# Pairs of heads in two bank sets, the second scale's row summed by VectorE, output tiles regrouped

## The chip, the cores and the metric

One core of a Trainium2 chip runs the whole kernel. Its engines are TensorE (PE: matrix products and transposes into PSUM; PEld is its weight load), VectorE (DVE), ScalarE (ACT), GpSimd (POOL) and SyncE (SP), which issues nearly all DMAs. Each engine works through its own queue in order and waits on semaphores. The metric is device microseconds of one execution; lower is better.

## The reference

One layer of a hybrid decoder for 256 tokens of width 1024, in float32. Six modulation rows (shift, scale and gate, twice) are silu(c) times a matrix of 1024 x 6144.

```
xn   = rmsnorm(x, norm1_g) * (1 + sc1) + sh1
q, k, v, ca, cg = split(xn @ w_in)            # 8 heads of 64; 512 convolution channels
q, k = rmsnorm of each head
s    = q k^T / 8 + rel_bias[bucket(distance)], masked to the past
y_attn = softmax(s) v                         # with 256 tokens one block: plain causal attention
a    = ca * sigmoid(cg); a = causal_dwconv(a, 31 taps)
a    = silu(group_norm(a, 8 groups))
x    = x + g1 * (concat(y_attn, a) @ w_out)
xn2  = rmsnorm(x, norm2_g) * (1 + sc2) + sh2  # sc2 is the second scale
h    = causal_dwconv(xn2 @ w_up, 3 taps); u, g = split(h)
out  = x + g2 * ((silu(g) * u) @ w_down)
```

## The kernel before

Weights come from memory as a stream of slots of 128 x 2048 floats (1 MB) into a ring of six raw buffers. SyncE issues the loads in the order of `LOADS`, and each waits until the buffer's last content has been used (L300 to L321). Every weight is split into a high part (ScalarE, `split_hi`, L463) and a low part, the remainder (VectorE, L769, or GpSimd, L399); a product of weights and activations is then three matrix products, high by high, high by low and low by high (L1217). Three buffers hold the split parts; a split waits until the slot three before it has been used (`w_used`).

The work of each engine is an order written out by hand, so the place of a call in the file is its place in that engine's queue. The stage that the change touches runs from the squares of q and k to the first two tiles of the up projection, in this order on TensorE (L1552 to L1764): sums of squares of q and k and their rows turned (`qk_squares`, `qk_rows_turn`), the V projection in four parts (`v_half`), statistics of the group norm (`gn_...`), the heads, the output projection, the second norm's statistics, and `up_first` and `up_second`.

The heads go in four pairs. For a pair, `pair_scores` writes both heads' scores into banks 0 and 1. VectorE adds the bias and takes the peak (`add_bias`, L977), ScalarE takes exponentials and their sums (`exps`, L589), VectorE divides (`weigh`, L987), TensorE turns the result back into the same banks (`head_turn`, L1493), ScalarE copies it (`turn_copy`, L597), and TensorE multiplies it with V (`pair_values`, L1500). The next pair's scores need the banks, and wait for both copies.

`late_row` (L1235) multiplies silu(c) by a loaded slot for the modulation rows that are needed late: eight slots `first_half` into bank 2 and four slots `scale2` into bank 7. The four `scale2` calls stand between the heads. ScalarE copies the finished rows out (`mod_rows_out`, L627), TensorE turns them into columns (`turn_mod_rows`, L1255), and VectorE makes the second scale of them (`scale2_columns`, L827). The second gate is made in another way: VectorE multiplies and adds whole slots (`g2_products`, L847), and TensorE sums the result over the partitions.

The output projection has eight input blocks i and eight output tiles n, two blocks to a weight slot; `out_part(i, tiles)` adds block i to some of the tiles, each of which has half a bank (`OUT_AT`, L274). `last_products` (L1607) adds the last two blocks tile by tile, and VectorE adds each finished tile to x (`x2_column`, L1075).

`up_first` (L1651) makes the first up tile while VectorE and ScalarE still make the normalised input block by block; `up_second` makes the second from products that are 512 wide.

## Time and profile before

| | us |
|---|---|
| median of 3 timed runs (lowest, highest) | 339.54 (339.33, 340.46) |
| the profiled execution | 340.62 |
| its span, first to last instruction | 338.7 |
| PE busy | 330.3 (98%) |
| DVE busy | 261.6 (77%) |
| ACT busy | 191.7 (57%) |
| POOL busy | 78.0 (23%) |
| mean granted TensorE clock, share of full speed | 0.999 |

A profile shows one execution. Busy time is the time in which an engine had an instruction under way; PE's ends are modelled, since its products overlap, so the distance from one start to the next tells more than the length of one. The span leaves out what lies before the first and after the last instruction. The chain of waits follows the execution back from its last instruction, at each step to what released it.

### The profile page before, as it was taken

Reading aid. Unit: us, or ns where it says so; the run is one execution under the profiler, and the core shown is the slowest. Engines: PE = TensorE matmul, PEld = TensorE weight load, DVE = VectorE, ACT = ScalarE, POOL = GpSimd, SP = SyncE. Lnnn points to the kernel's source line nnn. Section 1 sums busy time; section 2 is a strip of 40 time slices with the busy share of each in tenths; the row PEclk is TensorE's granted clock in tenths of the full one; section 3 lists DMA queues with packets and bytes.
Section 4 is the critical chain, followed back from the end, with each engine's and each line's share of the span. In section 5 each row is a group of like instructions: output and inputs, shape, how many; then the busy total and the mean of one; then the engine's idle time right before and its main releaser. Section 6 shows DMA issues by size and latency. Waiting matters only on the chain.

```text
span 338.7 us, 5762 instructions
## 1 busy us (share of the span) xinstructions
PE 330.3 (98%) x2139; PEld 275.6 (81%) x2139; DVE 261.6 (77%) x526; ACT 191.7 (57%) x309; POOL 78.0 (23%) x120
## 2 busy tenths in 40 slices
PE   7989999999899999999999999999999999999996
PEld 6667988877565789998888888888888878888985
DVE  1565699999866647477997898989898686868796
ACT  4643734517347785649876656565656556565630
POOL 7293089557972510300000000000000001000000
PEclk9999999999999999999999999999999999999999
DMA  7999998999996962405455575767676466520003
GB/s 270 426 421 417 420 350 288 331 352 365 348 395 228 426 235 102 151 0 215 160 174 199 179 305 194 291 209 292 219 276 225 171 198 238 153 98 0 0 2 124
DMA packets 15291, 80.00 MB, mean 236 GB/s; under 512 B 1686, under 2 KB 3102, under 8 KB 8096
## 3 DMA queue, kind: packets, MB, share of 16 engines
q1 hardware_dynamic: 14864, 78.97, 62.4%
q0 software_dynamic: 256, 0.54, 0.4%
q8 instruction: 17, 0.28, 0.3%
q10 hardware_dynamic: 144, 0.13, 0.1%
q14 instruction: 10, 0.08, 0.1%
HBM read 78.57 MB, written 1.06 MB: 235 GB/s over the span
## 4 chain that ended last, share of the span: by engine, by line
PE 87%; DMA 4%; ACT 4%; DVE 3%; issue 1%; SPq 0%; DVEq 0%
PE bank L1669 20%; PE bank L1220 12%; PE bank L1222 11%; PE bank L1221 11%; PE bank L1670 10%; DMA raw<-in_stream 3%; PE bank L1243 3%; PE bank L1282 2%; PE bank L1546 2%; PE bank L1547 2%; PE bank L1548 2%; PE bank L1271 2%; ACT w_hi L470 1%; DMA xt<-in_x_t 1%; PE bank L1489 1%; PE bank L1264 1%
## 5 line engine op out<-in xcount | busy, mean ns | idle before, releaser
L1669 PE MATMUL bank<-act_parts,w_hi 128*128 128x512 f32 x320 | 113.2, 398 | 0.1
L470 ACT ACTIVATE w_hi<-raw 128x2048 fp32r<-128x2048 f32 x41 | 78.5, 1914 | 27.9 <-DMA raw<-in_stream 22.7
L1670 PE MATMUL bank<-act_parts,w_lo 128*128 128x256 f32 x320 | 89.6, 280 | 0.0
L777 DVE TENSOR_TENSOR w_lo<-raw,w_hi 128x2048 fp32r<-128x2048 f32 x33 | 75.3, 2286 | 2.7 <-ACT w_hi L470 2.7
L1669 PEld LDWEIGHTS bank<-act_parts,w_hi 128*128 128x128 f32 x320 | 60.1, 188 | 15.1 <-DVE w_lo L777 0.4
L1670 PEld LDWEIGHTS bank<-act_parts,w_lo 128*128 128x128 f32 x320 | 60.4, 189 | 0.4
L409 POOL TENSOR_TENSOR w_lo<-raw,w_hi 128x512 fp32r<-128x512 f32 (+1 forms) x48 | 51.4, 1102 | 32.2 <-DMA raw<-in_stream 11.8
L903 DVE SCALAR_TENSOR_TENSOR bank<-glu,cols,bank 128x227 f32<-128x227 f32 (+28 forms) x116 | 44.1, 472 | 0.0
L1220 PE MATMUL bank<-act_parts,w_hi 128*128 128x256 f32 x144 | 42.4, 294 | 0.4 <-issue 0.4
L1221 PE MATMUL bank<-act_parts,w_hi 128*128 128x256 f32 x144 | 40.7, 282 | 0.0
L1222 PE MATMUL bank<-act_parts,w_lo 128*128 128x256 f32 x144 | 40.7, 282 | 0.0
L713 ACT ACTIVATE glu<-bank 128x256 f32<-128x256 f32 x40 | 13.2, 382 | 45.8 <-PE bank L1670 45.8
L1220 PE MATMUL bank<-w_hi,hid_hi 128*128 128x512 f32 (+1 forms) x92 | 35.5, 386 | 0.0
L1221 PE MATMUL bank<-w_lo,hid_hi 128*128 128x512 f32 (+1 forms) x92 | 35.5, 386 | 0.0
L1222 PE MATMUL bank<-w_hi,hid_lo 128*128 128x512 f32 (+1 forms) x92 | 35.4, 385 | 0.0
L1220 PEld LDWEIGHTS bank<-act_parts,w_hi 128*128 128x128 f32 x144 | 27.5, 191 | 6.6 <-issue 6.5
L454 POOL DMA_DIRECT2D gate_rows<-gates_b x1 | 0.6, 606 | 133.8 <-DVE gates_b L864 133.8
L1121 DVE TENSOR_TENSOR glu<-glu,bank 128x256 f32<-128x256 f32 x40 | 15.1, 418 | 20.3 <-ACT glu L713 20.1
L1221 PEld LDWEIGHTS bank<-act_parts,w_hi 128*128 128x128 f32 x144 | 27.5, 191 | 0.0
L1222 PEld LDWEIGHTS bank<-act_parts,w_lo 128*128 128x128 f32 x144 | 27.5, 191 | 0.0
L724 ACT ACTIVATE bias<-glu,cols 128x256 f32<-128x256 f32 x40 | 21.7, 594 | 0.0
L1220 PEld LDWEIGHTS bank<-w_hi,hid_hi 128*128 128x128 f32 x92 | 17.3, 188 | 4.6 <-issue 0.8
(215 smaller groups left out, 542.2 us busy)
## 6 DMA issues: line engine op xcount, KB each, us to landing
raw<-in_stream SPq DMA_DIRECT2D x55, 1024.0 KB, 5.8
raw<-in_stream SPq DMA_DIRECT2D x32, 512.0 KB, 7.4
xt<-in_x_t SPq DMA_DIRECT2D x2, 512.0 KB, 4.5
bias<-toeplitz_rows SPq DMA_DIRECT2D x1, 1024.0 KB, 12.0
xt<-in_x_t SPq DMA_DIRECT2D x1, 1024.0 KB, 6.8
out<-xmod SPq DMA_DIRECT2D x3, 256.0 KB, 2.0
gate<-gate_rows POOLq DMA_DIRECT2D x2, 256.0 KB, 4.7
gates_b<-in_ada_b_gates SPq DMA_DIRECT2D x1, 256.0 KB, 10.0
```

The source lines that it names most:

```text
L409: last = nc.gpsimd.tensor_tensor(w_lo[:, m % PARTS, a:a + n], slot(*SPLIT[m])[:, a:a + n], w_hi[:, m % PARTS, a:a + n].bitcast(f32), ALU.s ...
L470: nc.scalar.activation(w_hi[:, m % PARTS, :], slot(*SPLIT[m]), ACT.Copy).then_inc(hi_done, 1)
L713: nc.scalar.activation(up_sum[:, t % 2, g, :], bank[UP_BANK[t % 2][g]][:, 0:SEQ], ACT.Copy).then_inc(up_copied, 1)
L724: nc.scalar.activation(ug[:, t % 2, g, :], up_of(t, g), ACT.Identity, scale=col("ffn_w", (g * FT + t) * FFN_TAPS + 2), bias=col("ffn_b", g ...
L777: nc.vector.tensor_tensor(w_lo[:, m % PARTS, :], slot(*SPLIT[m]), w_hi[:, m % PARTS, :].bitcast(f32), ALU.subtract).then_inc(lo_done, 1)
L903: nc.vector.scalar_tensor_tensor(to, glu[:, j, CONV_TAPS - 1:CONV_TAPS - 1 + SEQ - back], w, conv_sum(j)[:, back:], ALU.mult, ALU.add).the ...
L1121: nc.vector.tensor_tensor(up_sum[:, t % 2, g, :], up_sum[:, t % 2, g, :], bank[UP_BANK[t % 2][g]][:, SEQ:2 * SEQ], ALU.add).then_inc(summe ...
L1220: nc.tensor.matmul(o, sh, mh, start=first, stop=False)
L1221: nc.tensor.matmul(o, sh, ml, start=False, stop=False)
L1222: return nc.tensor.matmul(o, sl, mh, start=False, stop=last)
L1669: nc.tensor.matmul(o[:, :], wh, act_parts[:, 2 * k:2 * k + 2, :], start=first, stop=False)
L1670: return nc.tensor.matmul(o[:, 0:SEQ], wl, act_hi[:, k, :], start=False, stop=last)
```

## The change

Eight edits, in the order of the stage:

1. ScalarE copies the rows of the q and k squares before it converts the first output weights.
2. Heads 0, 1, 4, 5 use banks 0 and 1, heads 2, 3, 6, 7 banks 7 and 2. There are four buffers for probabilities instead of two, and two for their turned copies (one lies in `glu`). `pair_scores(1)` follows `pair_scores(0)`; pairs 2 and 3 wait for the copies of the pair two before. Queues of ScalarE and VectorE are reordered to match.
3. `gate1_shift2_columns` and `gn_inverse` move ahead of the first bias on VectorE.
4. The `scale2` slots are no longer read by TensorE. VectorE adds eight products in `s2_part` (`s2_product`), eight small products on TensorE sum them over partitions into columns (`s2_columns`), and VectorE makes the scale from these.
5. SyncE's loads into the four buffers of `scale2` (the first four up slots) wait for `s2_step` instead of `ada_used`.
6. The output tiles are done in groups (0, 1, 2, 3, 7) and (4, 5, 6) instead of 0 to 3 and 4 to 7, since 4, 5 and 6 lie in banks 2 and 7.
7. ScalarE's two halves of the third and fourth output weights stand elsewhere in its queue.
8. In `up_first` the low products of a block follow the high ones of the next, and three 512-wide products of `up_second` are done between blocks (`AHEAD`).

The diff, cut to what the edits do:

```diff
-ROWS_USED = {x: n for n, x in enumerate(x for x in LOADS if x[0] in ("ada", "first_half", "scale2"))}
+ROWS_USED = {x: n for n, x in enumerate(x for x in LOADS if x[0] in ("ada", "first_half"))}
...
+PROBS = 4
...
+s2_part = gate[:, 0, :]
...
-prob = sb("prob", [P, 3, 384])
+prob = sb("prob", [P, PROBS, 384])
 prob_t = sb("prob_t", [P, 2, 384])
+prob_t_odd = glu[:, :, :].rearrange("p j s -> p (j s)")[:, 0:768].rearrange("p (e s) -> p e s", e=2)
...
-WIDE = range(1, FT - 1)
+WIDE, AHEAD = range(1, FT - 1), (2, 4, 6)
...
+S2_BANK = 0
+SCORE_BANK = ((0, 1), (7, 2))
...
+def prob_turned(h):
+
+    return (prob_t, prob_t_odd)[h // 2 % 2][:, h % 2, :]
+
+def head_bank(h):
+
+    return bank[SCORE_BANK[h // 2 % 2][h % 2]]
...

             if k0 == "gate2":
                 sp.wait_ge(g2_step, 2 * i0 + 2)
+            elif k0 == "scale2":
+                sp.wait_ge(s2_step, 2 * i0 + 2)
...
+    def exp_rows(h, t):
+
+        (a, b, _), n = ROWS[t], 2 * h + t
+        act.wait_ge(biased, n + 1)
+        nc.scalar.activation(prob[:, h % PROBS, a:b], prob[:, h % PROBS, a:b], ACT.Exp, scale=-1.0,
+                             bias=npeak[:, n:n + 1], accum_out=total[:, n:n + 1]).then_inc(exped, 1)
...
     def turn_copy(h):

         act.wait_ge(turned, h + 1)
-        if h >= 2:
-            act.wait_ge(attended, h // 2)
-        nc.scalar.activation(prob_t[:, h % 2, :], bank[h % 2][:, 0:384], ACT.Copy).then_inc(turned_copied, 1)
+        if h >= PROBS:
+            act.wait_ge(attended, (h - PROBS) // 2 + 1)
+        nc.scalar.activation(prob_turned(h), head_bank(h)[:, 0:384], ACT.Copy).then_inc(turned_copied, 1)
...
-    split_hi(SP_AT["out", 0])
     act.wait_ge(qk_ssq, 1)
     nc.scalar.activation(qk_rows[:, :], bank[6][:, :], ACT.Copy).then_inc(qk_rows_out, 1)
+    split_hi(SP_AT["out", 0])
...
     exps(0)
     exps(1)
+    exps(2)
+    exp_rows(3, 0)
+    v_out()
     turn_copy(0)
     turn_copy(1)
-    v_out()
-    exps(2)
-    exps(3)
+    exp_rows(3, 1)
     att_hi_part(0)
     turn_copy(2)
     turn_copy(3)
+    exps(4)
+    exps(5)
+    att_hi_part(1)
+    turn_copy(4)
     split_hi_half(out2, 0)
-    mod_rows_out()
-    exps(4)
-    att_hi_part(1)
-    exps(5)
-    split_hi_half(out2, 1)
-    turn_copy(4)
     turn_copy(5)
     exps(6)
     exps(7)
...
     turn_copy(6)
     turn_copy(7)
     gn_swish(0)
+    split_hi_half(out2, 1)
+    att_hi_part(3)
     gn_swish(1)
     gn_swish(2)
+    gn_swish(3)
     split_hi_half(out3, 0)
-    att_hi_part(3)
     split_hi_half(out3, 1)
-    gn_swish(3)
     split_hi(SP_AT["up", 0])
...
+    def s2_product(k):
+
+        arrived(dve, "scale2", k // 2)
+        some = slot("scale2", k // 2)[:, (k % 2) * D_MODEL:(k % 2 + 1) * D_MODEL]
+        if k == 0:
+            dve.wait_ge(qk_ssq, 1)
+            nc.vector.tensor_scalar(s2_part, some, silu_c[:, k:k + 1], None, ALU.mult).then_inc(s2_step, 1)
+        else:
+            dve.wait_ge(s2_step, k)
+            nc.vector.scalar_tensor_tensor(s2_part, some, silu_c[:, k:k + 1], s2_part, ALU.mult,
+                                           ALU.add).then_inc(s2_step, 1)
...
     def scale2_columns():

-        dve.wait_ge(mod_cols_ready, 1)
-        turned_rows = bank[TURN_BANK][:, :].rearrange("p (j q r) -> p q j r", j=4, q=4)
-        scale2 = scale[:, 1, :].rearrange("p (q j) -> p q j", q=2)
-        nc.vector.tensor_tensor(scale2, turned_rows[:, 0:2, :, 0], cols_of("sc2_b").rearrange("p (q j) -> p q j", q=2),
+        dve.wait_ge(s2_summed, 1)
+        nc.vector.tensor_tensor(scale[:, 1, :], bank[S2_BANK][:, 0:2 * KT:2], cols_of("sc2_b"),
                                 ALU.add).then_inc(mod_cols_read, 1)
         dve.wait_ge(mod_cols_read, 2)
-        nc.vector.tensor_tensor(scale2, turned_rows[:, 2:4, :, 0], scale2, ALU.add).then_inc(mod_cols_read, 1)
-        dve.wait_ge(mod_cols_read, 3)
         nc.vector.scalar_tensor_tensor(scale[:, 1, :], scale[:, 1, :], 1.0, cols_of("norm2_g"), ALU.add,
                                        ALU.mult).then_inc(mod_cols_read, 1)
-        dve.wait_ge(mod_cols_read, 4)
+        dve.wait_ge(mod_cols_read, 3)
...
     def add_bias(h):

         dve.wait_ge(scores, h // 2 + 1)
-        if h >= 2:
-            dve.wait_ge(turned, h - 1)
+        if h >= PROBS:
+            dve.wait_ge(turned, h - PROBS + 1)
...
+    gate1_shift2_columns()
+    gn_inverse()
     dve.wait_ge(bias_ready, 16)
-    add_bias(0)
-    add_bias(1)
-    gn_inverse()
-    gate1_shift2_columns()
+    for h in range(PROBS):
+        add_bias(h)
     weigh(0)
     weigh(1)
     gn_parts()
-    add_bias(2)
-    add_bias(3)
     weigh(2)
+    gn_scale(0)
+    gn_scale(1)
     weigh(3)
-    gn_scale(0)
     att_lo_part(0)
-    gn_scale(1)
+    gn_scale(2)
+    gn_scale(3)
     add_bias(4)
     add_bias(5)
-    att_lo_part(1)
     weigh(4)
     weigh(5)
-    gn_scale(2)
-    gn_scale(3)
+    att_lo_part(1)
+    s2_product(0)
     add_bias(6)
     add_bias(7)
     weigh(6)
     weigh(7)
     att_lo_part(2)
+    s2_product(1)
+    s2_product(2)
     mix_high(0)
     mix_low(0)
-    scale2_columns()
     att_lo_part(3)
+    s2_product(3)
     mix_high(1)
     mix_low(1)
+    s2_product(4)
     mix_high(2)
     mix_low(2)
+    s2_product(5)
     mix_high(3)
     mix_low(3)
     split_lo(SP_AT["out", 3])
+    s2_product(6)
+    s2_product(7)
     split_lo(SP_AT["up", 0])
     dve.wait_ge(x_again, 16)
     dve.wait_ge(g1_ready, 1)
...
     for n in range(KT):
         x2_column(n)
+        if n == 1:
+            scale2_columns()
...
+    def s2_columns():
+
+        pe.wait_ge(s2_step, KT)
+        pe.wait_ge(turned_copied, HEADS)
+        for n in range(KT):
+            last = nc.tensor.matmul(bank[S2_BANK][:, 2 * n:2 * n + 2], s2_part[:, n * P:(n + 1) * P], ones[:, 0:2],
+                                    start=True, stop=True)
+        last.then_inc(s2_summed, 1)
...
     def pair_scores(p):

-        pe.wait_ge(qk_normed, 2 * CT if p == 0 else 2 * (p + 1))
-        if p >= 1:
-            pe.wait_ge(turned_copied, 2 * p)
+        if p == 0:
+            pe.wait_ge(qk_normed, 2 * CT)
+        elif p == 1:
+            pe.wait_ge(g1_ready, 1)
+            pe.wait_ge(mod_cols_read, 1)
+        else:
+            pe.wait_ge(turned_copied, 2 * p - 2)
...
-                last = nc.tensor.matmul(bank[e][:, a:b], qk[r, p, t * P:(t + 1) * P], qk[r, p, SEQ:SEQ + b - a],
...
-        if i == 0 and tiles[-1] >= 6:
-            pe.wait_ge(mod_rows_ready, 2)
-            pe.wait_ge(g1_ready, 1)
-            pe.wait_ge(mod_cols_read, 1)
-            pe.wait_ge(gn_scaled, 2)
-        elif i == 0:
+        if i == 0:
             pe.wait_ge(gn_scaled, CT)
+            if tiles == tiles_b:
+                pe.wait_ge(turned_copied, HEADS)
         for n in tiles:
             last = out_product(i, n)
         return last
...
-    tiles_a, tiles_b = range(4), range(4, KT)
+    tiles_a, tiles_b = (0, 1, 2, 3, 7), (4, 5, 6)
...
     pair_scores(0)
+    pair_scores(1)
+    gn_turn()
     v_half(1, 1).then_inc(w_used, 1)
-    gn_turn()
     head_turn(0)
     head_turn(1)
-    late_ada(1)
-    pair_scores(1)
     gn_spread(0)
+    gn_spread(1)
     pe.wait_ge(v_ready, ST)
     pair_values(0)
-    late_ada(2)
     head_turn(2)
     head_turn(3)
-    late_ada(1)
     pair_scores(2)
     pair_values(1)
-    gn_spread(1)
-    out_part(0, tiles_b)
-    out_part(1, tiles_b)
+    out_part(0, tiles_a)
     head_turn(4)
     head_turn(5)
-    out_part(0, range(0, 2))
     pair_scores(3)
-    out_part(0, range(2, 4))
+    out_part(1, tiles_a)
     pair_values(2)
-    out_part(1, tiles_a).then_inc(w_used, 1)
     head_turn(6)
     head_turn(7)
     out_part(2, tiles_a)
-    pe.wait_ge(turned_copied, HEADS)
-    turn_mod_rows(0)
     pair_values(3)
+    out_part(0, tiles_b)
+    out_part(1, tiles_b).then_inc(w_used, 1)
     out_part(2, tiles_b)
-    out_part(3, tiles_a)
-    out_part(3, tiles_b).then_inc(w_used, 1)
+    out_part(3, range(KT)).then_inc(w_used, 1)
     out_part(4, range(KT))
     out_part(5, range(KT)).then_inc(w_used, 1)
     ready(SP_AT["out", 3])
...
-    last_products(range(KT - 1))
+    last_products(range(2))
+    s2_columns()
+    last_products(range(2, KT - 1))
     pe.wait_ge(att_lo, CT)
     nc.tensor.matmul(bank[5][:, 0:2 * ST], ones[:, :], to_group[:, 2:2 + 2 * ST], start=True, stop=False)
     last_products((KT - 1,))
+    pe.wait_ge(mod_cols_read, 2)
     nc.tensor.transpose(bank[0][:, 0:P], ident[:, :], ident[:, :]).then_inc(w_used, 1)
...
     def up_first():

-        m = SP_AT["up", 0]
+        m, m2 = SP_AT["up", 0], SP_AT["up", 1]
         ready(m)
+        pe.wait_ge(hi_done, m2 + 1)
+
+        def high(k):
+
+            pe.wait_ge(xn2_hi, k + 1)
+            for g, (wh, wl) in enumerate(weights(m, k * 2 * P + g * P, P) for g in range(2)):
+                nc.tensor.matmul(bank[UP_BANK[0][g]][:, 0:SEQ], wh, act_hi[:, k, :], start=(k == 0), stop=False)
+                nc.tensor.matmul(bank[UP_BANK[0][g]][:, 0:SEQ], wl, act_hi[:, k, :], start=False, stop=False)
+
+        def low(k):
+
+            pe.wait_ge(xn2_lo, k + 1)
+            for g in range(2):
+                last = nc.tensor.matmul(bank[UP_BANK[0][g]][:, 0:SEQ], weights(m, k * 2 * P + g * P, P)[0],
+                                        act_lo[:, k, :], start=False, stop=(k == KT - 1))
+            return last
+
         for k in range(KT):
-            wide, (xh, xl) = [weights(m, k * 2 * P + g * P, P) for g in range(2)], acts(k, 0, SEQ)
-            pe.wait_ge(xn2_hi, k + 1)
-            for g, (wh, wl) in enumerate(wide):
-                nc.tensor.matmul(bank[UP_BANK[0][g]][:, 0:SEQ], wh, xh, start=(k == 0), stop=False)
-                nc.tensor.matmul(bank[UP_BANK[0][g]][:, 0:SEQ], wl, xh, start=False, stop=False)
-            pe.wait_ge(xn2_lo, k + 1)
-            for g, (wh, wl) in enumerate(wide):
-                last = nc.tensor.matmul(bank[UP_BANK[0][g]][:, 0:SEQ], wh, xl, start=False, stop=(k == KT - 1))
-        last.then_inc(w_used, 1)
+            high(k)
+            if k >= 1:
+                low(k - 1)
+            if k in AHEAD:
+                wide_high(AHEAD.index(k))
+        low(KT - 1).then_inc(w_used, 1)
+
+    def wide_high(k):
+
+        wh, _ = weights(SP_AT["up", 1], k * 2 * P + P, P)
+        nc.tensor.matmul(bank[UP_BANK[1][1]][:, :], wh, act_parts[:, 2 * k:2 * k + 2, :], start=(k == 0), stop=False)
...
@@ -1679,7 +1720,11 @@
             for k in range(KT):
                 if g == 0 and k == SHARED_K:
                     ready(m)
-                last = wide_product(bank[UP_BANK[1][g]], k, weights(m, k * 2 * P + g * P, P), k == 0, k == KT - 1)
+                wh, wl = weights(m, k * 2 * P + g * P, P)
+                if g == 1 and k < len(AHEAD):
+                    nc.tensor.matmul(bank[UP_BANK[1][1]][:, 0:SEQ], wl, act_hi[:, k, :], start=False, stop=False)
+                else:
+                    last = wide_product(bank[UP_BANK[1][g]], k, (wh, wl), k == 0, k == KT - 1)
         last.then_inc(w_used, 1)
```

## Rows read from the trace of the kernel before

**Rows 1.** The chain that ended last: shares of the span by engine
```profile
PE 87%; DMA 4%; ACT 4%; DVE 3%; issue 1%; SPq 0%; DVEq 0%
```

**Rows 2.** Timeline of PE and ACT, 85 to 91: start, us, work, [idle before <-releaser]
```profile
85.38 1.04 PE L1382 MATMUL bank<-gate,to_group 128*32 128x512 f32 x8
...
90.37 0.66 PE L1392 MATMUL bank<-ident,mod_rows 128*128 128x128 f32 x4 [1.00 <-ACT mod_rows L646]
...
87.92 1.92 ACT L470 ACTIVATE w_hi<-raw 128x2048 fp32r<-128x2048 f32 x1 [2.65 <-DMA raw<-in_stream]
89.74 0.57 ACT L646 ACTIVATE mod_rows<-bank 128x512 f32<-128x512 f32 x1
```

**Rows 3.** The chain in order of time, 143 to 166: start, us, what
```profile
143.06 1.68 PE bank L1618 x16
...
146.36 0.49 DVE xmod L1097
...
163.08 2.21 DVE w_lo L777
165.33 0.50 PE bank L1669
```

**Rows 4.** Timeline of PE, 105 to 126, what goes and what follows it
```profile
105.70 1.06 PE L1243 MATMUL bank<-raw,silu_c 128*32 128x512 f32 x8
106.70 0.93 PE L1489 MATMUL bank<-qk 64*128 64x128 f32 x8
...
108.58 1.92 PE L1243 MATMUL bank<-raw,silu_c 128*32 128x512 f32 x16
...
125.30 0.60 PE L1258 MATMUL bank<-ident,mod_rows 128*128 128x128 f32 x4
...
125.83 0.87 PE L1508 MATMUL bank<-prob_t,gate 128*64 128x256 f32 x8
```

**Rows 5.** Groups, 99 to 130: work xcount | busy us, mean ns | idle before, releasers
```profile
L594 ACT ACTIVATE prob<-prob,npeak 128x128 f32<-128x128 f32 (+1 forms) x16 | 7.1, 445 | 2.4 <-DVE npeak L984 2.4
...
L984 DVE CUSTOM_DVE_ANT_0 prob<-bank,bias 128x128 f32<-128x128 f32 (+1 forms) x16 | 4.8, 355 | 6.7 <-PE bank L1489 6.7
L993 DVE TENSOR_SCALAR prob<-prob,rtotal 128x128 f32<-128x128 f32 (+1 forms) x16 | 4.6, 328 | 0.3
...
L602 ACT ACTIVATE prob_t<-bank 128x384 f32<-128x384 f32 x8 | 3.5, 486 | 3.4 <-PE bank L1497 3.4
...
L1497 PEld LDWEIGHTS bank<-ident,prob 128*128 128x128 f32 x24 | 2.7, 140 | 0.8 <-DVE prob L993 0.8
```

**Rows 6.** Timeline of DVE, 197 to 199: products of the second gate
```profile
197.06 0.75 DVE L855 TENSOR_SCALAR conv<-raw,silu_c 128x1024 f32<-128x1024 f32 x1
197.84 1.28 DVE L858 SCALAR_TENSOR_TENSOR conv<-raw,silu_c,conv 128x1024 f32<-128x1024 f32 x1
```

**Rows 7.** Timeline of DVE, 129 to 144
```profile
129.56 2.29 DVE L777 TENSOR_TENSOR w_lo<-raw,w_hi 128x2048 fp32r<-128x2048 f32 x1
...
138.55 0.88 DVE L1078 SCALAR_TENSOR_TENSOR xt<-bank,g,xt 128x256 f32<-128x256 f32 x2 [3.00 <-PE bank L1548]
...
142.99 0.48 DVE L1078 SCALAR_TENSOR_TENSOR xt<-bank,g,xt 128x256 f32<-128x256 f32 x1 [0.39 <-PE bank L1548]
```

**Rows 8.** Stretch of the last products: us, busy of PE, PEld, DVE, ACT, POOL, clock, DMA
```profile
136.90:142.79 5.89, 5.89 (x52) 5.89 (x51) 3.02 (x7) 4.48 (x8) 2.33 (x4) 1.00 0.42 171
```

**Rows 9.** Timeline of DVE and POOL, 15 to 26
```profile
15.97 2.28 DVE L797 TENSOR_TENSOR w_lo<-raw,w_hi 128x1536 fp32r<-128x1536 f32 x1
...
23.95 1.76 DVE L797 TENSOR_TENSOR w_lo<-raw,w_hi 128x1536 fp32r<-128x1536 f32 x1 [0.51 <-ACT w_hi L518]
...
15.88 0.76 POOL L392 TENSOR_TENSOR act_parts<-xmod,act_parts 128x256 fp32r<-128x256 f32 x1 [5.81 <-ACT act_parts L511]
```

**Rows 10.** Timeline of SP's DMA queue, 106.6 to 107.2: the first up weights
```profile
106.83 0.33 SPq L318 DMA_DIRECT2D raw<-in_stream  x1
```

**Rows 11.** All loads of L318: time from issue to landing
```profile
DMA to landing us min/median/max: 4.7/5.8/18.5
```

More of the change, by code:

```diff
@@ L587, in _ @@
                     first_taps()
[L589 to L595 removed]
+            def exp_rows(h, t):
[3 more added lines that the diff above has]
+                                     bias=npeak[:, n:n + 1], accum_out=total[:, n:n + 1]).then_inc(exped, 1)
+            def exps(h):
+                for t in range(len(ROWS)):
+                    exp_rows(h, t)
             def turn_copy(h):
                 act.wait_ge(turned, h + 1)
[L600 to L602 removed]
+                if h >= PROBS:
+                    act.wait_ge(attended, (h - PROBS) // 2 + 1)
+                nc.scalar.activation(prob_turned(h), head_bank(h)[:, 0:384], ACT.Copy).then_inc(turned_copied, 1)
             def att_hi_part(j):
@@ L992, in weigh @@
                 for t, (a, b, _) in enumerate(ROWS):
[L993 removed]
+                    last = nc.vector.tensor_scalar(prob[:, h % PROBS, a:b], prob[:, h % PROBS, a:b],
                                                    rtotal[:, 2 * h + t:2 * h + t + 1], None, ALU.mult)
@@ L1233, in ready, with late_row @@
                 pe.wait_ge(hi_done, m + 1)
-            def late_row(kind, i):
-                arrived(pe, kind, i)
-                to = bank[2] if kind == "first_half" else bank[7]
-                if (kind, i) == ("scale2", 0):
-                    pe.wait_ge(tap, PAIR_TAPS[0])
+            def late_row(i):
+                arrived(pe, "first_half", i)
                 for q in range(4):
-                    k = i if kind == "first_half" else 2 * i + q // 2
-                    last = nc.tensor.matmul(to[32 * q:32 * q + 32, :], silu_c[:, k:k + 1].to_broadcast([P, 32]),
-                                            slot(kind, i)[:, 512 * q:512 * q + 512], start=(i == 0),
-                                            stop=(i == (KT if kind == "first_half" else KT // 2) - 1))
+                    last = nc.tensor.matmul(bank[2][32 * q:32 * q + 32, :], silu_c[:, i:i + 1].to_broadcast([P, 32]),
+                                            slot("first_half", i)[:, 512 * q:512 * q + 512], start=(i == 0), stop=(i == KT - 1))
                 last.then_inc(ada_used, 1)
-            late_rows = [x for x in LOADS if x[0] in ("first_half", "scale2")]
+            late_rows = [i for kind, i in LOADS if kind == "first_half"]
             def late_ada(n):
                 for _ in range(n):
-                    late_row(*late_rows.pop(0))
-            def turn_mod_rows(to):
-                for j in range(4):
-                    last = nc.tensor.transpose(bank[to][:, j * P:(j + 1) * P], mod_rows[:, j * P:(j + 1) * P], ident[:, :])
-                last.then_inc(mod_cols_ready, 1)
+                    late_row(late_rows.pop(0))
+            def s2_columns():
[5 more added lines that the diff above has]
+                last.then_inc(s2_summed, 1)
             def keep_clock(n, to):
@@ L1496, in head_turn @@
                 for t in range(3):
-                    last = nc.tensor.transpose(bank[h % 2][:, t * P:(t + 1) * P], prob[:, h % 2, t * P:(t + 1) * P], ident[:, :])
+                    last = nc.tensor.transpose(head_bank(h)[:, t * P:(t + 1) * P], prob[:, h % PROBS, t * P:(t + 1) * P], ident[:, :])
                 last.then_inc(turned, 1)
@@ L1507, in pair_values @@
                         of_head = slice((2 * p + e) * 64, (2 * p + e + 1) * 64)
-                        last = nc.tensor.matmul(bank[5][64 * e:64 * e + 64, c:SEQ], v[:, block, of_head], prob_t[:, e, a:b],
+                        last = nc.tensor.matmul(bank[5][64 * e:64 * e + 64, c:SEQ], v[:, block, of_head], prob_turned(2 * p + e)[:, a:b],
                                                 start=(block == 0), stop=(block == 1))
```

16 lines of the change are left out of this document (3 added, 13 removed).

## Prediction, made before the changed kernel was timed

> **What bounds the kernel now.** I read the page first, its chain of waits before its busy shares: the chain that ended last is TensorE for 87%, and DMA, ScalarE and VectorE have 3 or 4% each [rows 1]. So time is gained where TensorE gets less work, or where one of its few waits goes. Next I read TensorE's timeline through the attention stage, about 85 to 147 us, which is where nearly all of the diff lies. There it waits visibly once: its transposes at 90.37 sat idle for 1.00 us behind a copy by ScalarE, which ran from 89.74, after a 1.92 us conversion that began at 87.92; the squares that this copy reads had started on TensorE at 85.38 [rows 2]. Third, I followed the chain out of the stage, to see who passes a gain on. After TensorE's squares at 143.06 it leaves TensorE: VectorE starts the second norm at 146.36, and from there VectorE and ScalarE alternate until VectorE's low part at 163.08 releases TensorE at 165.33; after that TensorE is the chain again [rows 3]. From 146.36 to 165.33 are 19.0 us that no TensorE work shortens. So what the change is worth is how much earlier TensorE is through with the squares; a microsecond saved between 147 and 165 is waited away at 165.
>
> **The change part by part.** All sums are against the profiled execution, 340.62 us with a span of 338.7; the median of the timed runs, 339.54, is 1.08 below it, and I take a gain off that median.
>
> *ScalarE's small copy goes ahead of the big conversion (L644 to L646).* The squares have ended by about 86.4, the conversion cannot start before its DMA at 87.92, and the copy takes 0.57, so it fits in front [rows 2]. The wait of 1.00 goes. Late next would be VectorE, which is still at its last convolution taps then; TensorE asks for what follows them only after twelve more products of the V projection, so nothing is. **Gain 1.0.**
>
> *The second scale's four loads leave TensorE.* L1243 held it from 105.70 to 106.70 for one load, 1.92 for two, and a fourth row is like the first: 1.0 + 1.9 + 1.0 = 3.9. The four transposes from 125.30 to 125.83 go too, 0.5 [rows 4]. **Gain 4.4**, if nothing fills the holes. These rows were also fill while heads were in ScalarE and VectorE, so the holes are priced below.
>
> *They come back as eight column sums behind the second of the last output tiles.* The nearest row is the norm's squares: eight float32 products with two columns, shown as 16 records, 1.68 [rows 3]. This lies on TensorE's path. **Cost 1.7.** Bounds: 0.8 if one record each, 1.84 by the busy time of the same work.
>
> *Pairs take turns in two bank sets.* Scores of pair 1 follow those of pair 0 at once, and later pairs no longer wait for the copies of the pair just before. I walked the new queue orders by hand with a head's costs: two exponentials 2 × 0.445 = 0.9 on ScalarE, two bias steps 0.7, two weightings and a reciprocal 0.8 on VectorE, a copy 0.4 to 0.5 [rows 5]. Its stations are estimates from these. Head 1's transposes end at 105.70 now [rows 4]; less 1.0, and with pair 1's scores (0.9) ahead of them, at 105.6. Two spreads 0.9, values 0.8, transposes 0.6, scores 0.9, values 0.8, the first output part 2.0, transposes 0.6 and pair 3's scores 0.9, with 0.75 of waits, end at 113.9. The last head's weights are ready after one bias step, two heads of exponentials and one weighting, 0.4 + 1.8 + 0.8, at 117.1. On this way and behind it TensorE waits at five places: 0.3 before the group-norm spread (VectorE's parts queue behind the weights of head 1), 0.2 before the first values (copies queue behind the V copies on ScalarE), 0.25 at the transposes of head 3, 0.4 at head 7, 0.1 before the third output part: 1.25. The kernel before has 0.8 of weight-load idle of the same kind at these transposes, some 0.5 of it beyond the load's lead [rows 5]. **Net cost 0.8.** Below, if no wait appears, it is a gain of 0.5; above, the fill was all needed and 3.9 comes back as waiting. I take the walk; the regrouped output tiles (five of eight can start while the second bank set is in use) give 2 us of products to fill each turn. Behind the added waits of pair 1's scores stands the last V product; they wait for two VectorE steps moved ahead of the bias, into VectorE's idle time before it (6.7 us in all before its bias steps [rows 5]).
>
> *VectorE's eight products.* The same work for the other gate shows 0.75 for the first and 1.28 for each further one [rows 6]: 0.75 + 7 × 1.28 = 9.7 on VectorE, hidden only if TensorE never waits for it. The first lies in a gap. After the last head's weights (117.1) stand seven products 9.0, eight mix steps about 2.9, two low parts 0.8 and the low part of the last output weights 2.29 [rows 7]: 132.1. TensorE's last products run from 136.90 to 142.79 now [rows 8]; 4.3 earlier (the sum below, before its 1.7) they begin at 132.6, and after two of eight tiles the column sums begin at about 134.1. That leaves 2.0. The low part itself (129.7) has 2.9.
>
> One thing eats into it. At 15.97 VectorE took 2.28 for a subtraction with both inputs in SBUF while GpSimd's subtraction ran (15.88, 0.76 long), and 1.76 for the same one at 23.95: 0.5 longer [rows 9]. Here GpSimd's second half of the third output weights, four pieces of that size, meets products 3 and 4 and mix steps. VectorE loses at most 4 × 0.76 = 3.0, at least nothing; I take 2.2, since three or four of its steps meet a piece, and so a wait of **0.3** (bounds 0 and 1.0) before the column sums. The Trainium skill ("SBUF — State Buffer", section "Who interferes with whom") goes further: a VectorE instruction with two SBUF inputs and a GpSimd instruction that reads SBUF shut each other out for a whole instruction, whoever starts first. Of VectorE's loss the rows agree (2.28 against 1.76); a loss of GpSimd no row here shows. By the page it would wait for two products of 1.28, and its half would be done some 2.6 us later, about as TensorE arrives: 0.3 more, a gain of 2.3 instead of 2.6.
>
> Behind the column sums on TensorE stand the last six output tiles; VectorE's two scale steps behind them fit between the columns of tiles 1 and 2.
>
> *SyncE.* The loads of the first four up weights waited for TensorE's rows (the first went out at 106.83 [rows 10]) and now wait for products 1, 3, 5, 7, so the first goes out near 118.9, with the reload of x behind it. At the median of 5.8 it lands at 124.7 [rows 11]. It is needed by 130.2, so that ScalarE's 1.92 conversion is done when VectorE gets to its low part at 132.1. Cost nothing; if the landing is late, see the rivals.
>
> *The first up tiles.* Three wide products are drawn ahead into TensorE's waits for the norm, and lows follow highs by one. TensorE gets to 165 earlier, and waits there for the row at 163.08 [rows 3]. Bounds: 0, and three busy times of 0.50 = 1.5. I take 0.
>
> Sum: 1.0 + 4.4 − 1.7 − 0.8 − 0.3 = 2.6 earlier at the squares, and so at the end. 340.6 − 2.6 = 338.0 in a profiled execution, **336.9** against the median.
>
> **The rivals.**
> *The heads go through with no wait, or the up tiles pay.* For it: two pairs in flight. Against it: ScalarE has about 0.9 per head and the V copies in one queue. Without the new waits and the lock 1.25 + 0.3 more: 335.4. Chance 0.15.
> *VectorE sets the stage.* For it: 9.7 us more in an in-order queue. Against it: the 2.0 left over. Were it 3.3 late instead of 2.0, 1.3 is waited at the column sums: 338.2. Chance 0.17.
> *The rows were only fill,* that is, the change takes nothing off. For it: four loads stood exactly between a pair's transposes and the next scores. Then 3.9 comes back: 1.0 + 0.5 − 1.7 = −0.2, and with some of the old waits gone 339.5. Against it: the walk. Chance 0.10.
> *Slower: the first up weights land late.* Place: SyncE's issue at 118.9, behind VectorE's product 1. At the longest landing, 18.5 [rows 11], they come at 137.4; conversion 1.92, low part 2.29 give 141.6, and only then does VectorE's queue reach the eight columns, at 0.44 each (half of 0.88 [rows 7]) and the scale steps 0.4: 145.5, where the last column ended at 143.47 before (142.99 + 0.48 [rows 7]). That is 2.0 slower: 341.5. It decides from a landing of about 16.4 on. Against it: few other transfers are out by then. Chance 0.08.
>
> **How the numbers follow.** Forecast 0.50 (its own range 336.1 to 337.7), rivals 0.15, 0.17, 0.10, 0.08. A measurement can tell about 0.3%, 1.0 us, from no change. Faster by that, below 338.5: 0.50 + 0.15 + 0.13 of the VectorE case = 0.78; within: 0.04 + 0.10 = 0.14; slower 0.08. The range runs from the first rival, a little beyond, 335.0, to the fill case, 339.4; it leaves out the slow case and the tail of the fast one.
>
> **What would show it.** The transposes at 90.37 start at once after the V products; no products of silu(c) with loaded rows on TensorE after 90; a group of 16 records of about 1.7 us on TensorE between output tiles 1 and 2, with at most 0.3 idle ahead of it; the squares 2.6 us earlier, VectorE's second norm as well, and a wait of about 1 us on TensorE at the third wide up tile that names VectorE's low part. It would be wrong if idle time at the heads' transposes and values adds up to over 2 us, if TensorE waits for the product sum for over 1 us, if VectorE's columns start late for want of up weights, or if 19.0 us is no longer the distance from the norm to that wide tile.

## The result, and the profile of the changed kernel

The changed kernel takes 338.59 us in the median of 18 runs (337.64 to 339.43); the kernel before, timed beside it, takes 339.62 (339.08 to 341.29, 18 runs). The ratio is 0.9966, 95% interval 0.9955 to 0.9977: faster by 1.2 us, between 0.8 and 1.5, where the forecast was 2.6. The direction came out as forecast and the time lies inside the range of 335.0 to 339.4, but the gain is less than half of the one forecast.

The profiled execution of the changed kernel took 339.15 us, with a span of 337.3. First, the timeline of TensorE and ScalarE where the copy was moved (start, us, engine, line, work; in brackets the idle time ahead and what ended it). It answers to [rows 2].

```profile
85.01 1.06 PE L1267 MATMUL bank<-raw,silu_c 128*32 128x512 f32 x8 [0.76 <-DMA raw<-in_stream]
85.89 1.04 PE L1408 MATMUL bank<-gate,to_group 128*32 128x512 f32 x8
...
89.74 0.60 PE L1418 MATMUL bank<-ident,mod_rows 128*128 128x128 f32 x4
...
87.00 0.60 ACT L658 ACTIVATE mod_rows<-bank 128x512 f32<-128x512 f32 x1 [1.97 <-PE bank L1408]
87.49 1.91 ACT L484 ACTIVATE w_hi<-raw 128x2048 fp32r<-128x2048 f32 x1
```

The copy goes first, the transposes start without waiting, 3.85 us after the squares; before it was 4.99. Here TensorE waited 0.76 for a load ahead of the squares, where before it did not, and the squares start 0.5 later than in [rows 2].

Next the places where TensorE waits in the heads (timeline of PE), and what VectorE and GpSimd do beside the last of them.

```profile
105.92 0.74 PE L1494 MATMUL bank<-rstd,from_group 40*128 40x256 f32 x4 [0.21 <-DVE rstd L1036]
...
107.09 0.87 PE L1538 MATMUL bank<-prob_t,gate 128*64 128x256 f32 x8 [0.43 <-ACT prob_t L620]
...
117.58 1.21 PE L1527 MATMUL bank<-ident,prob 128*128 128x128 f32 x6 [0.60 <-DVE prob L1014]
118.66 0.36 PE L1573 MATMUL bank<-act_parts,w_hi 128*128 128x256 f32 x1
```
```profile
115.97 1.56 DVE L1014 TENSOR_SCALAR prob<-prob,rtotal 128x128 f32<-128x128 f32 x2
...
117.63 0.55 DVE L1014 TENSOR_SCALAR prob<-prob,rtotal 128x128 f32<-128x128 f32 x2
...
121.33 0.83 DVE L978 TENSOR_TENSOR act_parts<-xmod,act_parts 128x256 fp32r<-128x256 f32 x1
...
123.78 0.82 DVE L973 CAST act_parts<-xmod 128x256 fp32r<-128x256 f32 x1
...
126.60 0.28 DVE L973 CAST act_parts<-xmod 128x256 fp32r<-128x256 f32 x1
126.91 0.42 DVE L978 TENSOR_TENSOR act_parts<-xmod,act_parts 128x256 fp32r<-128x256 f32 x1
...
114.56 2.81 POOL L423 TENSOR_TENSOR w_lo<-raw,w_hi 128x256 fp32r<-128x256 f32 x4 [11.45 <-ACT w_hi L491]
121.11 4.09 POOL L423 TENSOR_TENSOR w_lo<-raw,w_hi 128x256 fp32r<-128x256 f32 x4 [3.73 <-ACT w_hi L491]
```

The weighing of head 6 at 115.97 takes 1.56; that of head 7 at 117.63, and every other one, takes 0.55. Beside it GpSimd's first half of the third output weights runs, until 114.56 + 2.81 = 117.37. TensorE stands at 117.58 waiting for just that weighing.

Last, the way out of the stage, in the chain of waits (start, us, what), which answers to [rows 3].

```profile
135.12 1.68 PE bank L1283 x16
...
141.54 1.68 PE bank L1638 x16
...
144.85 0.49 DVE xmod L1125
...
161.55 2.21 DVE w_lo L790
163.81 0.50 PE bank L1710
```

The column sums (L1283) cost 1.68 and nothing waits ahead of them. The squares are at 141.54 instead of 143.06, 1.5 earlier. From the norm to the wide tile are 163.81 − 144.85 = 18.96 us; before it was 18.97.

### The profile page after: what moved, and what is told of

Same layout as the page of the kernel before. It is cut to its first block, busy times and chain, and to the rows that moved or that the text cites. A ratio compares the mean times of both kernels' runs of the same rounds, so it can differ in the third digit from the quotient of the medians.

```text
span 337.3 us, 5726 instructions
## 1 busy us (share of the span) xinstructions
PE 325.9 (97%) x2119; PEld 274.3 (81%) x2119; DVE 272.4 (81%) x533; ACT 191.5 (57%) x308; POOL 79.3 (24%) x120
## 4 chain that ended last, share of the span: by engine, by line
PE 81%; DMA 8%; ACT 4%; DVE 4%; SPq 1%; issue 1%; DVEq 0%; ACTq 0%
PE bank L1710 20%; PE bank L1248 12%; PE bank L1250 12%; PE bank L1249 12%; PE bank L1711 10%; DMA raw<-in_stream 8%; PE bank L1574 2%; PE bank L1575 2%; PE bank L1573 2%; PE bank L1267 2%; PE bank L1308 2%; ACT w_hi L484 1%; DVE act_parts L1132 1%; PE bank L1538 1%; PE bank L1519 1%
## 5 line engine op out<-in xcount | busy, mean ns | idle before, releaser
L423 POOL TENSOR_TENSOR w_lo<-raw,w_hi 128x512 fp32r<-128x512 f32 (+1 forms) x48 | 52.6, 1140 | 37.2 <-ACT w_hi L491 15.2
```

The source lines that it names most:

```text
L423: last = nc.gpsimd.tensor_tensor(w_lo[:, m % PARTS, a:a + n], slot(*SPLIT[m])[:, a:a + n], w_hi[:, m % PARTS, a:a + n].bitcast(f32), ALU.s ...
```

## The experiments

Single times scatter by about 2 us (1.8 in the changed kernel's 18 runs, 2.2 in the other's), so each profile was also read as three distances on TensorE, with starts from its timeline: A from the squares (85.38 in [rows 2]) to the transposes of the copied rows, B from there to the first up product, C from there to the end of the span. Us throughout:

```
kernel                           profiled run   squares at      A       B       C
before                               340.62        85.38     4.99   57.16   191.2
before, second execution             339.69        85.24     4.03   57.22   191.3
before, third execution              338.97        84.84     3.86   57.17   191.1
before + copy ahead                  339.45        85.42     3.83   57.12   191.2
changed                              339.15        85.89     3.85   56.28   191.3
changed, second execution            337.53        84.61     3.85   56.21   191.1
changed, copy undone                 338.85        85.50     3.99   56.29   191.3
changed, up tiles as before          339.01        85.78     3.83   56.26   191.2
changed, small products              338.40        85.17     3.85   56.24   191.2
changed, lock moved                  339.63        84.87     3.86   57.93   191.1
  and sums later                     339.46        85.50     3.85   57.25   191.1
  and low part earlier               339.58        86.08     3.85   56.88   191.0
  and columns earlier                337.83        85.46     3.83   55.62   191.1
  the same, second execution         337.67        85.22     3.87   55.58   191.1
```

C is the same everywhere, within 0.3. B is the stage that the change is about: 57.1 to 57.2 in all four executions with the attention stage of before, 56.2 to 56.3 in all five of the changed one in which GpSimd's half stayed where it was. What scatters is the start of the squares, by 1.5 us, and that arises ahead of this stage's work, where TensorE can wait for the stream of loads, as at 85.01 above.

**The copy alone, in the kernel before.** On ScalarE:

```
+            act.wait_ge(qk_ssq, 1)
+            nc.scalar.activation(qk_rows[:, :], bank[6][:, :], ACT.Copy).then_inc(qk_rows_out, 1)
             split_hi(SP_AT["out", 0])
-            act.wait_ge(qk_ssq, 1)
-            nc.scalar.activation(qk_rows[:, :], bank[6][:, :], ACT.Copy).then_inc(qk_rows_out, 1)
```

> The kernel before with one thing of the change alone: ScalarE copies the modulation rows ahead of its conversion of the output weights. Theory (the copy is on the path to the first transposes, as the chain of before shows): faster than before by 1.0 us, ratio about 0.997; in its trace the first transposes of the stretch start about 1 us earlier against the last late row. Rival (the wait only moves on to VectorE's taps or to the conversion that is now late): no change, within 0.2 us.

Measured: 339.47 against 339.51, ratio 0.9994 (0.9983 to 1.0005). Nothing that can be told from no change. But its profile did what the theory wanted: A went from 4.99 to 3.83, and B and C gave nothing back. Both can hold if the kernel before does not usually have the wait.

**The kernel before, profiled twice more,** unchanged.

> The kernel before, unchanged, profiled once more. Theory (the 1.00 us that its first transposes waited for the copied rows belongs to an execution in which the first output weights landed late, so that ScalarE's conversion ahead of the copy began at 87.92, 2.54 us after the first squares; other executions do not have it): the conversion begins less than 1.5 us after the first squares, the transposes wait under 0.3 us, and the profiled time is 339.0 to 339.8 us. Rival (every execution has the wait, and what the copy alone gained was given back somewhere else): the transposes wait 0.8 to 1.1 us again.

> The kernel before, unchanged, profiled a third time. As for the second: under 0.3 us of waiting at the first transposes by the theory, 0.8 to 1.1 us by the rival; by both, the distance from the transposes to the squares of the second norm stays 52.7 us, within 0.1.

Measured: A is 4.03 and 3.86, so of the 1.00 us some 0.2 and 0.0 are left; the times of these single executions are 339.69 and 338.97, and from the transposes to the squares of the second norm the timeline has 52.5 in all three. ScalarE and TensorE in the second execution:

```profile
85.24 1.04 PE L1382 MATMUL bank<-gate,to_group 128*32 128x512 f32 x8
89.27 0.66 PE L1392 MATMUL bank<-ident,mod_rows 128*128 128x128 f32 x4
```
```profile
86.82 1.92 ACT L470 ACTIVATE w_hi<-raw 128x2048 fp32r<-128x2048 f32 x1 [1.89 <-DMA raw<-in_stream]
88.64 0.58 ACT L646 ACTIVATE mod_rows<-bank 128x512 f32<-128x512 f32 x1
```

The conversion waits for the same load, but gets it 1.58 after the squares' start instead of 2.54, and then the copy behind it is early enough. Theory held on the wait (the 1.58 is a little over the 1.5 expected): neither of the two further executions has the 1.00 us of [rows 2].

**The copy put back, in the changed kernel** (the edit above reversed).

> The changed kernel with the copy of the modulation rows back behind ScalarE's conversion of the output weights. Theory (in most executions the weights land early enough for the copy to be done in time either way): at most 0.3 us slower than the changed kernel in the medians; its first transposes start 3.8 to 4.1 us after the first squares where the weights land early, and up to 5 us where they land late. Rival (the copy's 1.0 us, as forecast, is in every execution): 0.8 to 1.1 us slower, that is as slow as the kernel before.

Measured: ratio 0.9970 (0.9958 to 0.9981), median 338.75. The changed kernel, timed again beside it, gave 0.9954 (0.9938 to 0.9970), median 337.97; at first it had 0.9966. By the one the copy is worth 0.1 us, by the other 0.5 (by the medians 0.2 and 0.8, the last close to the rival), and A puts it at 0.14. The mean of A over the four executions with the copy behind is 4.22, against 3.85: 0.4. What puts the forecast's 1.0 out is the copy alone, where the interval ends at a gain of 0.6; where between 0.1 and 0.5 it lies was not settled.

> The changed kernel, unchanged, timed and profiled once more beside the two that follow. By every theory: ratio to the kernel before 0.9955 to 0.9977 as measured first; from the first transposes to the first matmul of the up layer 56.3 us again, with the 0.60 us of waiting for the weighing of head 6.

That second timing came out 0.0001 beyond the range expected, and B is 56.21, with the wait for head 6 at 0.59.

**GpSimd's half moved behind the last weighing.**

```
-            pool.wait_ge(weighed, 4)
+            pool.wait_ge(weighed, 8)
             split_lo_pieces(out2, 0, SLOT // 2, SLOT // 8)
```

> The changed kernel, but GpSimd starts on the first half of the third output weights after VectorE's last weighing of a head instead of after the fourth. Theory (the weighing of heads 6 and 7 that took 1.56 us beside GpSimd, against 0.55 us, is what the matmuls of these heads waited for): faster than the changed kernel by 0.8 us, between 0.5 and 1.0, and the wait of 0.60 us ahead of the products at line 1527 goes to under 0.2. Rival (the last heads wait for ScalarE's chain of exponentials and scales, and VectorE's delay lies beside it): no change, within 0.2 us. A second rival, slower by 0.3 to 1 us: the lock only falls on VectorE's products for the second scale, and GpSimd's second half comes too late for the third output part.

Measured: ratio 0.9999 (0.9977 to 1.0022), median 339.23, runs from 337.96 to 342.28. That time is a mixture: five of the twelve runs have a mean granted clock of 0.990 to 0.995 and a median of 340.68, the other seven have 0.999 or more and 338.35. By time the second rival won, by trace the theory did at the heads: both weighings take 0.55, the wait of 0.60 is gone, and from the transposes of the copied rows to the first product behind head 7 are 28.23 instead of 28.92. The rest of the stage lost more. Timelines of DVE, POOL and PE, then the stretches around the column sums (busy us of PE, PEld, DVE, ACT, POOL; the granted clock; DMA share and GB/s):

```profile
114.91 0.55 DVE L1014 TENSOR_SCALAR prob<-prob,rtotal 128x128 f32<-128x128 f32 x2
...
116.50 9.04 POOL L423 TENSOR_TENSOR w_lo<-raw,w_hi 128x256 fp32r<-128x256 f32 x8 [14.46 <-DVE prob L1014]
...
133.99 1.95 PE L1283 MATMUL bank<-ones,gate 128*128 128x2 f32 x16 [0.57 <-DVE gate L849]
```
```profile
132.73:136.73 4.00, 3.43 (x30) 3.21 (x29) 4.00 (x4) 1.42 (x2) 0.00 (x0) 1.00 0.39 117
136.73:140.73 4.00, 4.00 (x23) 4.00 (x22) 1.86 (x7) 1.49 (x5) 2.18 (x3) 0.57 1.02 430
```

All eight pieces of GpSimd's now lie beside VectorE's products and mix steps: 9.04 for eight, where four alone took 2.81. VectorE's last product is 0.57 late for the column sums, and in the stretch from 136.73 on, which begins 2.7 us behind the end of that wait, the granted clock is 0.57 over 4 us, most of it at the lower of its two levels (1.2 GHz). In between, at a clock of 1.00, TensorE had done the 16 short matmuls with two columns each and some output products.

**The column sums two output tiles later,** in the kernel with the lock moved.

```
-            last_products(range(2))
+            last_products(range(4))
             s2_columns()
-            last_products(range(2, KT - 1))
+            last_products(range(4, KT - 1))
```

and VectorE's `scale2_columns()` behind its fourth column instead of its second.

> The changed kernel with GpSimd's work on the third output weights behind the last weighing of a head, as in the experiment before, and the column sums of the second scale's row two output tiles later on TensorE (VectorE turns them into the scale after its fourth column instead of its second). Theory (moving the lock gained 0.69 us at the heads, and lost it because VectorE's eighth product was then 0.57 us late for the column sums and the granted clock fell to 0.57 for 4 us behind that wait): with 2.8 us more of cover both are gone, and the kernel is 0.7 us faster than the changed one, 0.5 to 0.9. Rival (VectorE is so late by then that its columns of the output, or the second norm, wait instead): no faster than the changed kernel.

Measured: 0.9953 (0.9939 to 0.9967), median 338.21. The wait at the column sums is gone; the profile shows a new one, and it is the rival's:

```profile
141.52 1.22 PE L1638 MATMUL bank<-ones,xmod 128*128 128x2 f32 x8 [0.18 <-POOL xmod L465]
```
```profile
142.00:146.00 4.00, 4.00 (x24) 4.00 (x24) 1.30 (x5) 0.71 (x3) 0.00 (x0) 0.57 0.99 416
```

VectorE is late with the columns, GpSimd's sums of squares behind them are 0.18 late, and the clock falls there instead. A gain over the changed kernel can't be told from this.

**And VectorE's low part of the fourth first-layer weights one step earlier.**

```
                     earlier_taps(t)
+                if m == m0 + 1:
+                    lows_until(m0 + 3)
```

> As the one before, and VectorE makes the low part of the fourth first-layer weights one step earlier, ahead of the gating of the first hidden tile, where it stands idle for 2.27 us. Theory (TensorE's wait at the third wide tile, which cost about 0.3 us, is for this low part): 0.3 us faster than the one before, 1.0 us faster than the changed kernel. Rival (the gating comes late in its place, and the wait moves to the hidden tile): no change against the one before, or 0.3 us slower.

Measured: 0.9959 (0.9944 to 0.9973), median 338.46. TensorE's wait at the third wide tile is gone from the trace, but C is 191.0, against 191.1 and 191.3 in the two executions of the changed kernel: no gain that the scatter lets one see, and by time the rival won. The clock fell again behind the same wait of 0.18; eight of the eleven runs have a mean granted clock of 0.994 or 0.995 (median 338.68), the other three 0.999 or more (337.54).

**And two columns ahead of the low part of the first up weights.**

```
             s2_product(7)
-            split_lo(SP_AT["up", 0])
             dve.wait_ge(x_again, 16)
 ...
+                if n == 1:
+                    split_lo(SP_AT["up", 0])
                 if n == 3:
                     scale2_columns()
```

> The kernel with the lock moved, the column sums two tiles later and the low part earlier; in it VectorE also makes the first two columns of the output ahead of the low part of the first up weights instead of behind it. Theory (without this, GpSimd's sums of squares came 0.18 us late, and behind that wait the granted clock fell to 0.57 or 0.50 for 4 us in two profiled executions): the wait at the squares goes, the clock stays at 1.00 there, the median is 1.0 us under the changed kernel (0.7 to 1.3) and the runs lie within 1.3 us of each other instead of 2.3. Rival (the clock falls at the second norm whatever is ahead of it): the clock falls there again, and the median is no more than 0.4 us under the changed kernel.

Measured: 0.9943 (0.9925 to 0.9960), median 337.76. Nothing waits at the squares any more, the clock stays at 1.00, and B is 55.62. The median is 0.8 us under the changed kernel's first one, but only 0.2 under the one timed beside it, where 0.7 to 1.3 was expected.

> The last kernel unchanged, timed once more, since it and the changed kernel lay 0.2 us apart in the medians of 6 and 7 runs, while the distances within their profiled executions differ by 0.85 us (0.66 from the first transposes to the up layer, 0.19 behind that). Theory (these distances hold in every execution and the stream of loads ahead of them only adds scatter): the ratio to the kernel before is 0.0025 under that of the changed kernel, that is 0.993 to 0.9945. Rival (in other executions the clock falls, or a wait appears, and gives it back): 0.9955 or more.

Measured: 0.9937 (0.9918 to 0.9957), median 337.44 (337.25 to 337.67). Theory held: this is a version that beats the kernel before by 2 us, and the changed one by 0.65 in B and by 0.001 to 0.003 in the ratio. In its trace the squares (their second half is the first line here) and the transposes behind them follow without a wait:

```profile
140.85 1.03 PE L1641 MATMUL bank<-ones,xmod 128*128 128x2 f32 x8
141.74 1.07 PE L1649 MATMUL bank<-ident,xt 128*128 128x128 f32 x8
```
```profile
137.00:141.00 4.00, 4.00 (x37) 4.00 (x36) 3.44 (x10) 2.37 (x6) 3.08 (x4) 1.00 1.01 424
141.00:145.00 4.00, 3.67 (x31) 3.28 (x32) 2.21 (x6) 1.63 (x5) 0.00 (x0) 1.00 1.01 424
```

**The up tiles in the old order.** `up_first` and `up_second` as before, each high part with its low part and no wide products drawn ahead.

> The changed kernel with the first two tiles after the second norm issued in the order of before. Theory (regrouping them is worth nothing, since what is gained by filling in high parts is waited away at the third wide tile): within 0.2 us of the changed kernel. Rival (the regrouping pays as much as the wait that it fills): slower than the changed kernel by 0.5 to 0.7 us.

Measured: 0.9965 (0.9952 to 0.9978), the changed kernel's own ratio; C is 191.2. In the old order the weight load of the third wide tile waits 0.25 for VectorE's low part (first line), in the changed kernel 0.58 (second line):

```profile
163.66 0.19 PEld L1691 LDWEIGHTS bank<-act_parts,w_hi 128*128 128x128 f32 x1 [0.25 <-DVE w_lo L790]
```
```profile
163.80 0.19 PEld L1710 LDWEIGHTS bank<-act_parts,w_hi 128*128 128x128 f32 x1 [0.58 <-DVE w_lo L790]
```

So 0.3 of what is drawn ahead is waited away there, and B and C show nothing of the rest.

**VectorE's products cut short.** Products 1 to 7 cover 8 of their 1024 columns (not of 512, as the expectation has it), so the kernel leaves out nearly all of that work and its second scale is not the reference's.

```
-                    nc.vector.scalar_tensor_tensor(s2_part, some, silu_c[:, k:k + 1], s2_part, ALU.mult,
+                    nc.vector.scalar_tensor_tensor(s2_part[:, 0:8], some[:, 0:8], silu_c[:, k:k + 1], s2_part[:, 0:8], ALU.mult,
```

> The changed kernel, in which VectorE's products 1 to 7 for the second scale's row cover 8 of 512 columns, so some 9 us of VectorE's work are left out, and the scale that comes out is not the reference's. Theory (VectorE's new work lies beside the matmuls and sets the end of nothing but the one spot of the lock): 0 to 0.3 us faster than the changed kernel. Rival (VectorE sets the end of the stage from the heads to the squares): faster by 1.0 to 1.6 us.

Measured: 0.9964 (0.9951 to 0.9977), B 56.24 with 0.59 of waiting for head 6 again. VectorE's 9 us of products set nothing in the changed kernel.

## Why the prediction was right and wrong, by its steps

The distances from one start to the next on TensorE within B, added up by the kind of work, say where the gain of B went. Idle time is what the timeline shows ahead of a product; the last column is the second execution of the version with the columns earlier.

```
us                                            before   changed   columns earlier
late rows and their transposes                  4.37         -              -
column sums                                        -      1.70           1.70
transposes of the heads                         2.70      3.40           3.55
idle: spread, first values, head transposes        -      1.35           0.64
everything else                                50.09     49.83          49.69
B                                              57.16     56.28          55.58
```

- **The copy, +1.0: wrong.** The order of events is as told, the size is 0.1 to 0.5. The wait was read from one execution that was 1.08 us above the median. The prediction noted those 1.08 us and subtracted them at the end as a constant, instead of asking where in the trace they lie. The row itself gave a hint: the conversion ahead of the copy had waited 2.65 us for a DMA [rows 2], and against the squares that conversion began 1.0 us earlier in the second execution.
- **The rows off TensorE, +4.4, and the column sums, −1.7: right.** The late rows had held TensorE for 3.84 and their transposes for 0.53, together 4.37; the sums take 1.70, with no wait ahead.
- **Heads' waits, −0.8, and the lock, −0.3: too small.** B shrank by 0.9 (57.2 to 56.3), not by 4.4 − 1.7 − 0.8 − 0.3 = 1.6. The idle time of 1.35 is 0.21 at the spread, 0.43 at the first values and 0.71 at the transposes of heads 6 and 7. With the lock moved away from the heads and its followers given cover, the 0.71 is gone and B is 55.6. So the lock took some 0.65 instead of 0.3, and the heads without it 1.1 instead of 0.8. The 0.5 credited for old waits does not show: the weight loads of the heads' transposes stood idle for 0.8 in the kernel before and for 0.8 again in the version with the columns earlier. Why these transposes take longer was not taken apart. The condition that the prediction set against itself, over 2 us of idle time at the heads' transposes and values, did not come about by TensorE's products, which show 0.71 + 0.43 = 1.1.
- **The place of the lock: wrong, and this is the step in the heads that failed.** The prediction set GpSimd's second half against VectorE's products and let the column sums wait. That half does meet them, and costs nothing, as nothing waits there. The first half meets the weighing of head 6, where TensorE does wait. The walk says nothing of the first half, and it reckoned with VectorE instructions that have two inputs in SBUF; the weighing has one. The Trainium skill ("SBUF — State Buffer", section "Who interferes with whom") names copies, casts and `tensor_scalar` among what can take the pair of ports shared with GpSimd, when their operands allow it. The trace agrees for both kinds that this kernel has, the weighing (1.56 against 0.55) and the cast (0.82 against 0.28).
- **The lock on GpSimd's side: there, and half of what was reckoned.** GpSimd's second half takes 4.09 beside VectorE's products, 3.14 where these are cut short and 2.81 for the half that goes first. The rule of the Trainium skill in the same section, that the two engines shut each other out, had stood as a possibility: 2.6 later for GpSimd's half, worth 0.3. The trace agrees that GpSimd loses too, by 1.3. It cost nothing: the half was done at 125.20, and no wait of TensorE names it.
- **VectorE's eight products, hidden: right** (the cut products change B by 0.04). **The up tiles, nothing: right.** **The distance of 19.0 us: right** (18.96), both its ends being 1.5 us earlier. **The wait of about 1 us at the third wide tile: wrong**; its weight load waited 0.58, against 0.42 before.
- **The first up weights:** SyncE's load went out at 119.74, near the 118.9 forecast, and VectorE's columns waited for no weights.
- **Two small sums are off:** from 113.9 the stations of the heads add up to 116.9, not 117.1, and a loss of 2.2 against a margin of 2.0 leaves 0.2, not 0.3. Neither changes the account.

Of the rivals, "VectorE sets the stage" came nearest in size (338.2), and not in its cause: with VectorE's products cut short the kernel stays as it is. What came about was a mixture that none of them named: a wait that is not in every execution, and a lock one step further ahead. The time lies inside the range although these two steps failed, because the range reaches up to the case in which the rows were only fill.

## What to carry to other kernels

A wait that ends with a DMA landing has the size of that execution; before it is priced, ask whether the profiled time is the median's, and if not, look for the difference in such waits first. When an engine's order is changed, lay every other engine's long stretches beside the new times of each step, one by one, and price a lock where somebody waits, not where it is longest. A step that gains in one place moves what it had covered: here each cure had to be followed through the next two waits until it paid.

## What the runs showed of the hardware

The clock fell behind waits as short as 0.18 us: in the experiments with the lock moved the granted clock was 0.57 for 4 us (0.50 in one stretch of 2 us) after a wait of 0.57 or 0.18 next to a run of two-column matmuls, and stayed at 1.00 in the same place where that wait was gone. With the wait of 0.18 and the fall, TensorE's squares of the second norm started 6.25 us ahead of the first up product (140.35 to 146.60), without them 4.64 (140.27 to 144.91): the fall cost far more than the wait itself. Waits of 0.43 and 0.60 between the heads of the changed kernel left the clock at 1.00, so the length of a wait alone does not decide. What does was not taken apart: the fall was seen in three profiled executions, and a version with the wait but without the short matmuls beside it was not run. The mean clock of all runs points the same way: it is 0.999 or more in all twelve runs of the version with the columns earlier, and 0.995 or less in sixteen of the 29 runs of the other three versions with the lock moved.

VectorE and GpSimd working against each other back to back both slow down: eight of GpSimd's pieces took 9.04 us beside VectorE's products and casts, 1.13 each, against 0.70 each in the four that went beside the heads; the casts beside them took 0.82 against 0.28. In the heads it was VectorE that lost, 1.56 against 0.55 at one weighing.
